# Memory attention in a decoder-layer kernel: head pairs over 64 rows each, values product with V as weights, probabilities normalised before it

## The chip, the core and the metric

The kernel runs one decoder layer on one NeuronCore of a Trainium2 chip. The metric is the device time of one execution in microseconds (us). Engines are named PE (TensorE, matrix products and transposes), DVE (VectorE), ACT (ScalarE), POOL (GpSimd) and SP (the engine that here only issues transfers). Each engine runs its own list of instructions in order; semaphores tie the lists together.

## The reference

The layer has 1024 tokens of width 1024, all float32. After two kinds of sequence mixing comes the output projection `w_out`, then memory attention, then a router and a mixture of experts. The change touches memory attention alone:

```python
h = rms_norm(x, norm_x)
q = rms_norm((h @ wq).reshape(B, S, 4, 64), q_norm) * 64 ** -0.5
k, v = split(rms_norm(mem, norm_mem) @ wkv)      # 256 memory rows, 4 heads of 64
p = softmax(einsum('bshd,bmhd->bhsm', q, rms_norm(k, k_norm)), axis=-1)
o = einsum('bhsm,bmhd->bshd', p, v).reshape(B, S, 256)
x = x + o @ wo
```

So each token has 4 rows of 256 probabilities, and an output of 256 numbers that `wo` (256 by 1024) turns into an addition to the residual stream.

## The kernel before

The kernel is a row of phases. The one that matters is `phase_mix`, from the output projection to the router's logits. It works on 8 tiles of 128 tokens. Each tile goes through six stages, A to F, and each stage is a transpose ("turn") of its input, an evacuation of the transposes by ACT, and a product:

- A: attention output times `w_out`, two halves of 512 columns; DVE adds them to the residual (`residual`), ACT sums the squares (`squares_A`), POOL raises to the power -1/2, DVE writes the normed `h1`.
- B: `h1` times `wq` (256 columns). ACT copies the result to `qraw`, DVE and POOL norm it to `qn`.
- C: scores. `qn` is transposed to two blocks of 128 rows, two heads in each. The keys `m.kmT` hold, for each block, head 0 with rows 64 to 127 zero and head 1 with rows 0 to 63 zero, side by side in 512 columns; so two products over 128 rows give the four heads. DVE takes the negated maximum `nm`, ACT writes the exponentials to `pr` and their sums to `den`.
- D: values. `pr` (unnormalised) is transposed, 8 blocks; each transposed block is the weights, 64 columns of V (`m.vm`) move, and 8 products give the output `ov` with tokens on the partitions. DVE scales it by `rden` (the reciprocal of `den`) into `om`.
- E: `om` is transposed (2 blocks, one turn), evacuated, and multiplied by `wo`; DVE adds both halves to the residual, ACT sums squares, POOL, then DVE writes the normed `h3`.
- F: `h3` times the router weights (36 columns); DVE adds the bias (`lg`), and `choose` picks group and experts by some 17 small operations.

The stages are pipelined over tiles by `AGE`: step st works on tile st-0 in A, st-1 in B, up to st-5 in F. There are 13 steps, 0 to 12. Within a step PE goes through `ORDER = "EFDCBA"`: it turns E, turns F, multiplies E, turns D, multiplies F, turns C, multiplies D, turns B, multiplies C, turns A, multiplies B, multiplies A. A product therefore always stands behind the next stage's turn. Two PSUM buffers `tp` take the transposes in rotation, and a turn waits until ACT has emptied the buffer that it wants.

ACT in each step: evacuates E, evacuates F, sums the squares of A (of the step before), evacuates D, evacuates C, sums the squares of E, evacuates B and A, then exponentials, then `qraw`. DVE in each step: reciprocal of `den` (for D), then the work of E, F, D, C, B in this order, then `choose`, and last the work of A: both halves of the residual, and `h1`, which is written only in the next step's time, since A's second half is the last product of a step and the squares follow it. The product of E waits for all of A's residual (the two share the PSUM buffers `pj`), and the product of B waits for `lg` of F (they share `qb`).

SP issues the loads of each tile (`load`), the store of `h3`, and behind the last `h3` the weights of experts 2 and 3. Step 2 is the first with C, step 3 the first with D, step 4 with E, step 5 with F; step 7 is the last with A, 8 with B, 9 with C, 10 with D, 11 with E.

Of the kernel before, what the change touches and what calls it, by code (L numbers as in the profile page):

```python
# [25 lines left out]
ALU = mybir.AluOpType  # L26
# [14 lines left out]
MH = 4  # L41
# [1139 lines left out]

AGE = dict(A=0, B=1, C=2, D=3, E=4, F=5)
ORDER = "EFDCBA"
TURNS = dict(A=2, B=2, C=1, D=2, E=1, F=2)


def phase_mix(nc, m, io):
# [8 lines left out]
    with ExitStack() as st:  # L1196
# [7 lines left out]
        h1, h3, junk = sb("xh1", [P, D]), sb("xh3", [P, D]), sb("xjunk", [P, D], BF16)  # L1204
        pr = sb("xpr", [P, MH, NMEM])
        big, e8, key, km = [sb("x" + n, [P, c]) for n, c in (("big", NE), ("e8", EG), ("key", EG), ("km", 1))]
        qraw, qn, q2, om = [sb("x" + n, [P, 256]) for n in "qraw qn q2 om".split()]
        turned_to = {X: sb("xT" + X, [P, n, P]) for X, n in dict(A=8, B=8, C=2, D=8, E=2, F=8).items()}
        nm, den, rden, stq, pwq = [sb("x" + n, [P, 4]) for n in "nm den rden stq pwq".split()]
        ssA, msA, rsA, ssE, msE, rsE = [sb("x" + n, [P, 1]) for n in "ssA msA rsA ssE msE rsE".split()]  # L1210
# [3 lines left out]
        qb, ov = ps("xqb"), ps("xov")  # L1214
        s = {n: sem("x_" + n) for n in (
            "w_in turned evac mmA mmB mmC mmD mmE mmF x1 x2 sqA sqE msA msE msB rsA rsE rsB h1 h3 h3out qraw qn nmax "
            "expd om lg chain late_in").split()}
        o_in = [sem("x_o0"), sem("x_o1")]
        ocv = m.oc_d.rearrange("(t p) d -> t p d", p=P)
        xv = io["x"].rearrange("(t p) d -> t p d", p=P)  # L1220
# [2 lines left out]
        with nc.Block() as block:  # L1223
# [30 lines left out]
            @block.tensor  # L1254
            def _(pe):
                def turn(X, t):
                    f = use[X, t]
                    src = dict(A=lambda k: o[t % 2][:, k * P:(k + 1) * P], B=lambda k: h1[:, k * P:(k + 1) * P],
                               C=lambda k: qn[:, k * P:(k + 1) * P],
                               D=lambda k: pr[:].rearrange("p h c -> p (h c)")[:, k * P:(k + 1) * P],  # L1260
                               E=lambda k: om[:, k * P:(k + 1) * P], F=lambda k: h3[:, k * P:(k + 1) * P])[X]
                    if X == "A":
                        pe.wait_ge(o_in[t % 2], 32 * (t // 2 + 1))
                    else:
                        ready, n = dict(B=(s["h1"], 1), C=(s["qn"], 1), D=(s["expd"], MH), E=(s["om"], 1), F=(s["h3"], 1))[X]
                        pe.wait_ge(ready, n * (t + 1))
                    for j in range(TURNS[X]):
                        if f + j >= 2:
                            pe.wait_ge(s["evac"], f + j - 1)
                        for k in range(4 if TURNS[X] == 2 else 2):  # L1270
                            last = nc.tensor.transpose(tp[(f + j) % 2][:, k * P:(k + 1) * P], src(4 * j + k),
                                                       m.c("ident"))
                        last.then_inc(s["turned"], 1)

                def dense(X, t, out, w, n, kt):
                    for k in range(kt):
                        last = nc.tensor.matmul(out, turned_to[X][:, k, :], w(k), start=k == 0, stop=k == kt - 1)  # L1277
                    last.then_inc(finished[X], 1)

                finished = dict(A=s["mmA"], B=s["mmB"], C=s["mmC"], D=s["mmD"], E=s["mmE"], F=s["mmF"])  # L1280

                def product(X, t):
                    pe.wait_ge(s["evac"], use[X, t] + TURNS[X])
                    if X in "AE":

                        first, second = (t, max(0, t - AGE["E"] + 1)) if X == "A" else (min(NT, t + AGE["E"]), t)
                        if first:
                            pe.wait_ge(s["x1"], 2 * first)
                        if second:
                            pe.wait_ge(s["x2"], 2 * second)  # L1290
                        w, kt = (m.w_out, KT) if X == "A" else (m.wo, 2)
                        for half in range(2):
                            dense(X, t, pj[half][:], lambda k: w[:, k, 512 * half:512 * half + 512], 512, kt)
                    elif X == "B":
                        f_before = max(0, t + AGE["B"] - AGE["F"] + 1)
                        if t:
                            pe.wait_ge(s["qraw"], t)
                        if f_before:
                            pe.wait_ge(s["lg"], min(NT, f_before))
                        dense(X, t, qb[:, 0:256], lambda k: m.wq[:, k, :], 256, KT)  # L1300
                    elif X == "F":
                        pe.wait_ge(s["w_in"], 64)
                        b_before = min(NT, t + AGE["F"] - AGE["B"])
                        pe.wait_ge(s["qraw"], b_before)
                        if t:
                            pe.wait_ge(s["lg"], t)
                        dense(X, t, qb[:, 0:36], lambda k: wr[:, k, :], 36, KT)
                    elif X == "C":
                        if t:
                            pe.wait_ge(s["expd"], MH * t)  # L1310
                        for a in range(2):
                            last = nc.tensor.matmul(sc[:, a * 512:(a + 1) * 512], turned_to[X][:, a, :],
                                                    m.kmT[:, a].rearrange("p a c -> p (a c)"), start=True, stop=True)
                        last.then_inc(s["mmC"], 1)
                    elif X == "D":
                        if t:
                            pe.wait_ge(s["om"], t)
                        for h in range(MH):
                            for k in range(2):
                                last = nc.tensor.matmul(ov[:, h * HD:(h + 1) * HD], turned_to[X][:, 2 * h + k, :],  # L1320
                                                        m.vm[:, k, h * HD:(h + 1) * HD], start=k == 0, stop=k == 1)
                        last.then_inc(s["mmD"], 1)

                pe.wait_ge(m.w_out_in, 48)
                for step in steps:
                    for k, (X, t) in enumerate(step):
                        turn(X, t)
                        if k:
                            product(*step[k - 1])
                    product(*step[-1])  # L1330

            @block.scalar
            def _(act):
                counts = dict(A=(s["mmA"], 2), B=(s["mmB"], 1), C=(s["mmC"], 1), D=(s["mmD"], 1), E=(s["mmE"], 2), F=(s["mmF"], 1))

                def evac(X, t):
                    f = use[X, t]
                    if t:
                        sm, n = counts[X]
                        act.wait_ge(sm, n * t)  # L1340
                    for j in range(TURNS[X]):
                        act.wait_ge(s["turned"], f + j + 1)
                        k = 4 if TURNS[X] == 2 else 2
                        nc.scalar.activation(turned_to[X][:, 4 * j:4 * j + k, :],  # L1344
                                             tp[(f + j) % 2][:, 0:k * P].rearrange("p (k q) -> p k q", k=k), ACT.Copy,
                                             scale=m.mqgain[:] if X == "C" else 1.0).then_inc(s["evac"], 1)

                def work(X, t):
# [3 lines left out]
                    elif X == "E":  # L1352
                        act.wait_ge(s["x2"], 2 * t + 2)
                        nc.scalar.activation(junk[:], m.x1[:, t, :], ACT.Square, accum_out=ssE[:]).then_inc(s["sqE"], 1)
                    elif X == "B":
                        act.wait_ge(s["mmB"], t + 1)
                        nc.scalar.activation(qraw[:], qb[:, 0:256], ACT.Copy).then_inc(s["qraw"], 1)
                    elif X == "C":
                        act.wait_ge(s["nmax"], t + 1)
                        for h in range(MH):  # L1360
                            nc.scalar.activation(pr[:, h, :], sc[:, h * NMEM:(h + 1) * NMEM], ACT.Exp,
                                                 bias=nm[:, h:h + 1], accum_out=den[:, h:h + 1]).then_inc(s["expd"], 1)

                def squares_A(st):

# [30 lines left out]
            def _(dve):  # L1396
# [31 lines left out]
                def work(X, t):  # L1428
# [21 lines left out]
                    elif X == "C":  # L1450
                        dve.wait_ge(s["mmC"], t + 1)
                        if t:
                            dve.wait_ge(s["expd"], MH * t)
                        nc.vector.tensor_reduce(nm[:], heads(sc[:], MH), AX.X, ALU.max, negate=True
                                ).then_inc(s["nmax"], 1)
                    elif X == "D":
                        dve.wait_ge(s["mmD"], t + 1)
                        if t:
                            dve.wait_ge(s["turned"], use["E", t - 1] + 1)
                        nc.vector.tensor_tensor(heads(om[:], MH), heads(ov[:, 0:256], MH),  # L1460
                                                bc(rden[:].unsqueeze(2), [P, MH, HD]), ALU.mult).then_inc(s["om"], 1)
                    elif X == "E":
                        residual(t, s["mmE"], s["x2"])
                        dve.wait_ge(s["sqE"], t + 1)
# [14 lines left out]
                for step in steps:  # L1479
                    for X, t in step:  # L1480
                        if X == "D":
                            dve.wait_ge(s["expd"], MH * (t + 1))
                            done(nc.vector.reciprocal(rden[:], den[:]))
                    todo = dict(step)
                    for X in "EFDCB":
                        if X in todo:
                            work(X, todo[X])
                    if "F" in todo:
# [535 lines left out]
```

## Time and profile before

| | |
|---|---|
| median of 3 runs | 1602.13 us (1602.12 to 1605.62) |
| profiled execution | 1602.32 us, of which the span is 1600.5 us |
| PE busy over the span | 1407.8 us (88%) |
| DVE, ACT, POOL busy | 564.3 us, 398.4 us, 203.1 us |
| `phase_mix` on PE | from 871.1 to 1147.2 us of the span |
| expert phase | until the end, its weights arriving at some 370 GB/s |

Times in the rows are microseconds from the start of the span. In a timeline row the first number is the start, the second the time from the start of the first to the end of the last instruction of the row, then engine, line, operation, what is written and read, shapes and count; in brackets stands the idle time of the engine ahead of it and what ended it. Consecutive products overlap by some 0.15 us, so the distance between two starts is what an operation costs PE. A float32 product is recorded as two MATMUL instructions, a transpose as one.

### The profile page before, as it was taken

The numbers are of one execution on the slowest core, as the hardware profiler recorded it, in microseconds if no ns is written. First come the engines' busy times: TensorE is split into PE (matmuls) and PEld (weight loads), VectorE is DVE, ScalarE is ACT, GpSimd is POOL, SyncE is SP. The second block draws the span as 40 slices with busy tenths as digits, with TensorE's granted clock in tenths as the row PEclk, the third lists the DMA queues.
The fourth block names the chain that finished last, engine by engine and source line by source line (L and its number), as shares of the span: only waits on it lengthen the run. The fifth ranks groups of instructions, "written<-read, shape, count | busy, mean of one in ns | idle before, by whom it ended". The sixth has DMA issues, their size and how long they took to land. (4 is left out here: it accounts for less than half of the span.)

```text
span 1600.5 us, 16935 instructions
## 1 busy us (share of the span) xinstructions
PE 1407.8 (88%) x6098; PEld 868.7 (54%) x6118; DVE 564.3 (35%) x1130; ACT 398.4 (25%) x974; POOL 203.1 (13%) x250
## 2 busy tenths in 40 slices
PE   6999999999866699999995799998549999999980
PEld 2555555555445587888874455655424444444430
DVE  1323432234363357555452122444531111111115
ACT  1111111111115445544441122323101111111110
POOL 1121211122110021110000000000011111111104
PEclk9999999999987669999997999999669999999995
DMA  9311100112086211100503001110518999999938
GB/s 367 103 38 53 53 27 27 53 40 66 1 296 237 74 33 42 39 2 27 224 7 122 27 27 40 53 40 27 180 57 278 372 368 371 372 366 371 368 136 315
DMA packets 126916, 227.96 MB, mean 142 GB/s; under 512 B 6272, under 2 KB 82304, under 8 KB 126720
## 3 DMA queue, kind: packets, MB, share of 16 engines
q1 hardware_dynamic: 118640, 197.17, 35.1%
q0 software_dynamic: 7056, 25.69, 4.2%
q10 hardware_dynamic: 1152, 4.19, 0.8%
q8 instruction: 43, 0.70, 0.2%
q14 instruction: 25, 0.20, 0.0%
HBM read 185.09 MB, written 41.94 MB: 142 GB/s over the span
## 5 line engine op out<-in xcount | busy, mean ns | idle before, releaser
L437 PE MATMUL pj<-arena,xT 128*128 128x512 f32 (+1 forms) x768 | 315.3, 564 | 15.2 <-DMA gcol<-in_gcol 15.2
L1719 PE MATMUL egu<-arena,exT 128*128 128x512 f32 x512 | 228.1, 599 | 1.2 <-issue 1.2
L437 PEld LDWEIGHTS pj<-arena,xT 128*128 128x128 f32 x768 | 143.3, 191 | 156.7 <-issue 136.3
L1719 PEld LDWEIGHTS egu<-arena,exT 128*128 128x128 f32 x512 | 95.8, 192 | 110.7 <-issue 110.2
L1118 DVE TENSOR_REDUCE anm<-asc 128x1 f32<-128x640 f32 (+7 forms) x128 | 90.6, 708 | 124.1 <-PE asc L1022 123.4
L1079 ACT ACTIVATE ap<-asc,anm 128x640 f32<-128x640 f32 (+7 forms) x128 | 89.8, 701 | 159.6 <-DVE anm L1118 149.3
L1707 PE MATMUL eyp<-arena,ehT 128*128 128x512 f32 x256 | 115.2, 593 | 1.1 <-ACT ehT L1750 1.1
L1277 PE MATMUL xpj<-arena,xTA 128*128 128x512 f32 x256 | 112.8, 599 | 0.7 <-ACT xTA L1344 0.7
L228 ACT ACTIVATE raw<-pj,xr 128x512 f32<-128x512 f32 (+1 forms) x48 | 31.4, 655 | 300.0 <-PE pj L437 300.0
L1777 DVE TENSOR_TENSOR eh<-esg,egu 128x256 f32<-128x256 f32 x32 | 13.5, 421 | 220.7 <-ACT esg L1756 220.7
L1033 PE MATMUL atp<-early,ap 128*128 128x128 f32 x528 | 84.5, 285 | 5.1 <-ACT apT L1090 4.4
L1048 PE MATMUL aov<-vs,apT 128*128 128x64 f32 x576 | 77.4, 281 | 6.1 <-DVE arena L1132 3.7
L1277 PEld LDWEIGHTS xpj<-arena,xTA 128*128 128x128 f32 x256 | 49.2, 193 | 59.7 <-issue 58.3
L1048 PEld LDWEIGHTS aov<-vs,apT 128*128 128x128 f32 x576 | 72.6, 199 | 11.2 <-ACT apT L1090 8.2
L1707 PEld LDWEIGHTS eyp<-arena,ehT 128*128 128x128 f32 x256 | 46.1, 190 | 47.2 <-issue 45.9
L362 DVE TENSOR_TENSOR inT<-in,early 128x512 f32<-128x512 f32 x16 | 11.1, 692 | 152.7 <-PE in L476 152.5
L1033 PEld LDWEIGHTS atp<-early,ap 128*128 128x128 f32 x528 | 59.2, 147 | 9.6 <-issue 7.2
L1048 PE MATMUL aov<-vw,apT 128*128 128x64 f32 x480 | 63.8, 276 | 0.0
L1048 PEld LDWEIGHTS aov<-vw,apT 128*128 128x128 f32 x480 | 62.4, 201 | 0.0
L1756 ACT ACTIVATE esg<-egu 128x256 f32<-128x256 f32 x32 | 12.3, 384 | 200.8 <-PE egu L1719 200.8
L437 PE MATMUL in<-arena,xT 128*128 128x512 f32 x128 | 56.2, 592 | 0.0
L1404 DVE TENSOR_TENSOR x<-x,xpj 128x512 f32<-128x512 f32 x32 | 22.0, 687 | 92.0 <-PE xpj L1277 91.6
(317 smaller groups left out, 1940.5 us busy)
## 6 DMA issues: line engine op xcount, KB each, us to landing
arena<-in_w_gate SPq DMA_DIRECT2D x32, 1024.0 KB, 7.4
arena<-in_w_up SPq DMA_DIRECT2D x32, 1024.0 KB, 9.7
arena<-in_w_down SPq DMA_DIRECT2D x32, 1024.0 KB, 11.5
y_d<-ey SPq DMA_DIRECT2D x32, 512.0 KB, 9.6
arena<-in_w_in SPq DMA_DIRECT2D x6, 2048.0 KB, 18.2
y_d<-arena SPq DMA_DIRECT2D x2, 4096.0 KB, 18.6
x<-in_x ACTq DMA_DIRECT2D x8, 512.0 KB, 3.8
xT<-in_xT SPq DMA_DIRECT2D x8, 512.0 KB, 4.0
```

What stands on the lines that cost most here:

```text
L228: nc.scalar.activation(raw[:, c, 0:n], src[:, 0:n], ACT.Copy, scale=xr[:]).then_inc(s["raw"], 1)
L437: last = nc.tensor.matmul(dst[:, 0:n], xT[i % 2][:, k, :], w[c][:, k, :], start=k == 0, stop=k == KT - 1)
L1033: last = nc.tensor.transpose(tp[f % 2][:, b * P:(b + 1) * P], probs[u % 2][:, (k + b) * P:(k + b + 1) * P], m.c("ident"))
L1048: last = nc.tensor.matmul(ov[branch][:, h * HD:(h + 1) * HD], pT[u % 2][:, b, :], v[:, at:at + HD], start=b == 0, stop=b == n - 1)
L1079: nc.scalar.activation(probs[u % 2][:, 0:n * P], sc[u % 2][:, 0:n * P], ACT.Exp, bias=nmax[:, u % 4:u % 4 + 1], accum_out=den[i % 2][:, br ...
L1118: nc.vector.tensor_reduce(nmax[:, u % 4:u % 4 + 1], sc[u % 2][:, 0:n * P], AX.X, ALU.max, negate=True).then_inc(s["nmax"], 1)
L1277: last = nc.tensor.matmul(out, turned_to[X][:, k, :], w(k), start=k == 0, stop=k == kt - 1)
L1404: nc.vector.tensor_tensor(m.x1[:, t, c], m.x1[:, t, c], pj[half][:], ALU.add).then_inc(mark, 1)
L1707: last = nc.tensor.matmul(yp[half][:], hT[:, c, :], m.down[k][:, c, 512 * half:512 * half + 512], start=c == 0, stop=c == 1)
L1719: last = nc.tensor.matmul(gu[k % 2][:], xT[k % 2][:, c, :], m.gateup[k][:, c, :], start=c == 0, stop=c == KT - 1)
L1756: nc.scalar.activation(sg[k % 2][:], gu[k % 2][:, 0:FF], ACT.Silu).then_inc(s["silu"], 1)
L1777: nc.vector.tensor_tensor(h[k % 2][:], sg[k % 2][:], gu[k % 2][:, FF:2 * FF], ALU.mult).then_inc(s["h"], 1)
```

## The change

The tile's exponentials are divided by their sum before they are transposed: behind the reciprocal, DVE multiplies all of `pr` (128x1024) by `rden`, and the turn of D now waits for that (`probs`), no longer for the exponentials (`expd`). The scores are four products over 64 rows and 256 columns, one for each head; the even head uses rows 0 to 63 of the array, the odd one rows 64 to 127, and `place` puts them in different PSUM banks. The values product has 64 columns of V as weights and the transposed probabilities (128 columns) moving; the even head writes PSUM partitions 0 to 63, the odd one 64 to 127. So `ov` is the transposed output already: ACT copies it in one operation to `turned_to["E"]` (semaphore `oT`), the turn of E and its two transposes are gone (`TURNS["E"]` is 0), and so is the scaling of `om`.

```diff
-TURNS = dict(A=2, B=2, C=1, D=2, E=1, F=2)
+TURNS = dict(A=2, B=2, C=1, D=2, E=0, F=2)
...
+        place = lambda h: h % 2 * 2 + h // 2
...
-                        ready, n = dict(B=(s["h1"], 1), C=(s["qn"], 1), D=(s["expd"], MH), E=(s["om"], 1), F=(s["h3"], 1))[X]
-                        pe.wait_ge(ready, n * (t + 1))
+                        pe.wait_ge(dict(B=s["h1"], C=s["qn"], D=s["probs"], F=s["h3"])[X], t + 1)
...
-                    pe.wait_ge(s["evac"], use[X, t] + TURNS[X])
+                    if X == "E":
+                        pe.wait_ge(s["oT"], t + 1)
+                    else:
+                        pe.wait_ge(s["evac"], use[X, t] + TURNS[X])
...
-                        for a in range(2):
-                            last = nc.tensor.matmul(sc[:, a * 512:(a + 1) * 512], turned_to[X][:, a, :],
-                                                    m.kmT[:, a].rearrange("p a c -> p (a c)"), start=True, stop=True)
+                        for h in range(MH):
+                            r = slice(HD * (h % 2), HD * (h % 2) + HD)
+                            last = nc.tensor.matmul(sc[:, place(h) * NMEM:(place(h) + 1) * NMEM],
+                                                    turned_to[X][r, h // 2, :], m.kmT[r, h // 2, h % 2, :],
+                                                    start=True, stop=True)
...
-                            pe.wait_ge(s["om"], t)
-                        for h in range(MH):
+                            pe.wait_ge(s["oT"], t)
+                        for a in range(MH // 2):
                             for k in range(2):
-                                last = nc.tensor.matmul(ov[:, h * HD:(h + 1) * HD], turned_to[X][:, 2 * h + k, :],
-                                                        m.vm[:, k, h * HD:(h + 1) * HD], start=k == 0, stop=k == 1)
+                                for h in (2 * a, 2 * a + 1):
+                                    r = slice(HD * (h % 2), HD * (h % 2) + HD)
+                                    last = nc.tensor.matmul(ov[r, a * P:(a + 1) * P], m.vm[:, k, h * HD:(h + 1) * HD],
+                                                            turned_to[X][:, 2 * h + k, :], start=k == 0, stop=k == 1)
...
-                        turn(X, t)
+                        if TURNS[X]:
+                            turn(X, t)
...
+                    if X == "E":
+                        act.wait_ge(s["mmD"], t + 1)
+                        nc.scalar.activation(turned_to[X][:], ov[:, 0:256].rearrange("p (k q) -> p k q", k=2),
+                                             ACT.Copy).then_inc(s["oT"], 1)
...
-                    elif X == "D":
-                        dve.wait_ge(s["mmD"], t + 1)
-                        if t:
-                            dve.wait_ge(s["turned"], use["E", t - 1] + 1)
-                        nc.vector.tensor_tensor(heads(om[:], MH), heads(ov[:, 0:256], MH),
-                                                bc(rden[:].unsqueeze(2), [P, MH, HD]), ALU.mult).then_inc(s["om"], 1)
...
                             done(nc.vector.reciprocal(rden[:], den[:]))
+                            nc.vector.tensor_tensor(pr[:], pr[:], bc(rden[:].unsqueeze(2), [P, MH, NMEM]),
+                                                    ALU.mult).then_inc(s["probs"], 1)
                     todo = dict(step)
-                    for X in "EFDCB":
+                    for X in "EFCB":
```

## Rows read from the trace of the kernel before

**Rows 1.** Windows: start and end, length, then busy time of each engine, clock, DMA.
```profile
871.10:1147.20 276.10, 254.78 (x1024) 157.80 (x1024) 95.09 (x232) 77.85 (x184) 16.94 (x24) 0.95 0.14 52
```

**Rows 2.** Timeline of PE in step 5.
```profile
995.37 0.38 PE L1271 MATMUL xtp<-early,xom 128*128 128x128 f32 x2
...
996.78 3.60 PE L1277 MATMUL xpj<-arena,xTE 128*128 128x512 f32 x8
1000.21 1.04 PE L1271 MATMUL xtp<-early,xpr 128*128 128x128 f32 x8
...
1005.66 1.88 PE L1312 MATMUL xsc<-kmT,xTC 128*128 128x512 f32 x4
...
1008.25 3.62 PE L1277 MATMUL xqb<-arena,xTB 128*128 128x256 f32 x16
1011.71 13.90 PE L1277 MATMUL xpj<-arena,xTA 128*128 128x512 f32 x32
```

**Rows 3.** Timeline of DVE and ACT in step 5, before and during the turns.
```profile
995.64 0.69 DVE L1404 TENSOR_TENSOR x<-x,xpj 128x512 f32<-128x512 f32 x1 [6.18 <-PE xpj L1277]
...
997.47 1.05 ACT L1351 ACTIVATE xjunk<-x 128x1024 bf16<-128x1024 f32 x1
...
999.59 1.28 DVE L1438 SCALAR_TENSOR_TENSOR xh<-x,xrsA,xgx 128x1024 f32<-128x1024 f32 x1 [0.72 <-POOL xrsA L1393]
1000.79 0.17 DVE L1483 RECIPROCAL xrden<-xden 128x4 f32<-128x4 f32 x1
...
1003.68 1.05 ACT L1354 ACTIVATE xjunk<-x 128x1024 bf16<-128x1024 f32 x1
...
1005.80 2.03 DVE L1473 SCALAR_TENSOR_TENSOR xh<-x,xrsE,xgf 128x1024 f32<-128x1024 f32 x1 [0.72 <-POOL xrsE L1393]
1007.65 0.20 DVE L1477 TENSOR_TENSOR lg<-xqb,xbr 128x36 f32<-128x36 f32 x1
```

**Rows 4.** Groups of DVE by form: a float32 tensor_tensor of 1024 columns elsewhere.
```profile
L1167 DVE TENSOR_TENSOR aqlo<-aq,aqhi 128x1024 fp32r<-128x1024 f32 x1 | 1.2, 1226 | 7.1 <-ACT aqhi L1085 7.1
```

**Rows 5.** Timeline of PE at 53 us: 8 products over 64 rows, 4 over 128.
```profile
51.19 1.88 PE L437 MATMUL pj<-arena,xT 128*128 128x512 f32 x4
53.00 1.16 PE L476 MATMUL in<-rqT,rkT 64*128 64x128 f32 x16
54.10 1.16 PE L482 MATMUL stp<-raw,rk 128*128 128x128 f32 x8
```

**Rows 6.** Timeline of PE in step 3.
```profile
942.31 1.04 PE L1271 MATMUL xtp<-early,xpr 128*128 128x128 f32 x8
...
945.47 2.00 PE L1320 MATMUL xov<-vm,xTD 128*128 128x64 f32 x16
```

**Rows 7.** Timeline of PE in step 4: the turn of E, and the values product.
```profile
967.97 0.38 PE L1271 MATMUL xtp<-early,xom 128*128 128x128 f32 x2
...
972.97 1.90 PE L1320 MATMUL xov<-vm,xTD 128*128 128x64 f32 x16
```

**Rows 8.** Timeline of PE in step 2, behind a wait.
```profile
918.75 1.97 PE L1271 MATMUL xtp<-early,xh 128*128 128x128 f32 x8 [4.09 <-DVE xh L1438]
920.52 3.62 PE L1312 MATMUL xsc<-kmT,xTC 128*128 128x512 f32 x4
```

**Rows 9.** Windows of PE alone: start and end, length, busy, clock, DMA.
```profile
918.75:924.00 5.25, 5.25 (x13) 0.50 0.00 0
```

**Rows 10.** Timeline of PE and DVE in steps 8 to 11.
```profile
1098.19 3.69 PE L1277 MATMUL xqb<-arena,xTB 128*128 128x256 f32 x16 [0.43 <-DVE lg L1477]
...
1101.72 0.38 PE L1271 MATMUL xtp<-early,xom 128*128 128x128 f32 x2
...
1108.33 0.18 DVE L1483 RECIPROCAL xrden<-xden 128x4 f32<-128x4 f32 x1
...
1118.39 5.30 PE L1277 MATMUL xpj<-arena,xTE 128*128 128x512 f32 x8
...
1129.70 0.69 PE L1271 MATMUL xtp<-early,xom 128*128 128x128 f32 x2 [1.62 <-DVE xom L1460]
```

More of the change, by code:

```diff
@@ L1206, in phase_mix @@
         big, e8, key, km = [sb("x" + n, [P, c]) for n, c in (("big", NE), ("e8", EG), ("key", EG), ("km", 1))]
-        qraw, qn, q2, om = [sb("x" + n, [P, 256]) for n in "qraw qn q2 om".split()]
+        qraw, qn, q2 = [sb("x" + n, [P, 256]) for n in "qraw qn q2".split()]
         turned_to = {X: sb("xT" + X, [P, n, P]) for X, n in dict(A=8, B=8, C=2, D=8, E=2, F=8).items()}
@@ L1216, in phase_mix @@
             "w_in turned evac mmA mmB mmC mmD mmE mmF x1 x2 sqA sqE msA msE msB rsA rsE rsB h1 h3 h3out qraw qn nmax "
-            "expd om lg chain late_in").split()}
+            "expd probs oT lg chain late_in").split()}
+        place = lambda h: h % 2 * 2 + h // 2
         o_in = [sem("x_o0"), sem("x_o1")]
@@ L1260, in turn @@
                                D=lambda k: pr[:].rearrange("p h c -> p (h c)")[:, k * P:(k + 1) * P],
-                               E=lambda k: om[:, k * P:(k + 1) * P], F=lambda k: h3[:, k * P:(k + 1) * P])[X]
+                               F=lambda k: h3[:, k * P:(k + 1) * P])[X]
                     if X == "A":
@@ L1360, in work @@
                         for h in range(MH):
-                            nc.scalar.activation(pr[:, h, :], sc[:, h * NMEM:(h + 1) * NMEM], ACT.Exp,
-                                                 bias=nm[:, h:h + 1], accum_out=den[:, h:h + 1]).then_inc(s["expd"], 1)
+                            at = place(h)
+                            nc.scalar.activation(pr[:, h, :], sc[:, at * NMEM:(at + 1) * NMEM], ACT.Exp,
+                                                 bias=nm[:, at:at + 1], accum_out=den[:, h:h + 1]).then_inc(s["expd"], 1)
                 def squares_A(st):
```

## The prediction

> **What bounds the kernel now.** I read the page first: PE is busy 1407.8 of 1600.5 us, and the stretch that the change touches is `phase_mix`. Then the windows: between 871.1 and 1147.2 us PE is busy 254.8 of 276.1 us, DVE only 95.1 [rows 1]. So inside this stretch PE sets the time wherever it has no gap, and a gap of PE is a loss. The timeline of PE shows step 5 (steps 6 and 7 repeat it) as a chain without gaps: from 995.37 until A's product, which starts at 1011.71 and takes 13.90, of which 0.17 overlap with what follows; 30.07 us [rows 2]. The timeline of the other engines shows how near they come. At the start of a step, DVE is still busy with A of the step before: residual at 995.64, squares on ACT at 997.47, `h1` from 999.59, and only then, at 1000.79, the reciprocal of `den` [rows 3]. Further on, `lg` ends at 1007.85 and the product of B, which waits for it, starts at 1008.25 [rows 2, 3]: 0.40 us of slack. In step 8, where A's turn no longer stands between, B does wait 0.43 us for `lg` [rows 10]. These two places decide the case.
>
> What follows `phase_mix` (route, experts) begins behind the last `h3`, the loads of experts 2 and 3 too. It moves as a block, so each us won or lost here is one of the total.
>
> **The change part by part.** Times are from the start of a step, that is from the end of A's product; step 5 starts at 995.37.
>
> *Scores.* Two products of 512 columns cost PE 1.72 us (their record of 1.88 less the 0.16 of overlap) [rows 2]. Now there are four of 256. Serially they cost what B's eight of 256 cost by half: (1011.71-1008.25)/2 = 1.73 us, no gain [rows 2]. Whether two run at once is shown elsewhere in this trace: 8 products over 64 rows, alternating between halves and banks, take 54.10-53.00 = 1.10 us, 0.137 each, where the 4 over 128 rows behind them take 0.99 (1.16 less the overlap), 0.248 each [rows 5]. That ratio of 0.55 gives 0.95 us. Bounds 0.87 and 1.73 (no overlap); I take 0.95, the nearest row having the same arrangement: 0.8 us less.
>
> *Values.* 8 products of 64 moving columns cost about 1.75 us (record 1.90 to 2.00) [rows 6, 7]. Now 8 of 128 columns with 64 weight columns: one after the other 8 x 0.248 = 1.98, side by side as in the 64-row case 8 x 0.137 = 1.10 [rows 5]. No row shows two halves of the output written at once, so both ends stay; I take 1.2: 0.5 less (bounds 0.7 less, 0.25 more). Together with the scores about 1.3 us of PE a step; the range is 0.25 more to 1.55 less.
>
> The first product over 64 rows starts at 53.00, and the ones before it, four instructions from 51.19 at 0.43 us each, are through at 52.91: 0.1 us is lost at the switch. The Trainium skill (TensorEngine Tiling, "Key Properties") says that changing the tiling mode drains TensorE. The row agrees with a small drain. Four switches a step, into and out of either product, would by that row be 0.4 us; if the 1.10 us above hold part of it, less. I take 0.1 off the gain: s = 1.2 us a step.
>
> *Turn of E.* Two transposes go, 0.22 us of PE (0.38 less the overlap) [rows 2]. ACT's copy of `ov` replaces its evacuation of E, same size. It can run during A's product of the step before, since the values product is long over, so ACT is 0.4 us earlier at the squares of A. In steps 9 to 11, where no A covers, the copy stands behind the exponentials.
>
> *Scaling of `om`* goes: 0.42 us of DVE, behind `lg` and so mostly off the path; in the last steps it was on it ([rows 10]: a wait of 1.62 us that `om` ended).
>
> *Normalisation.* This is the expensive part. A float32 tensor_tensor of 1024 columns takes 1.23 us on DVE [rows 4]. It stands behind the reciprocal, thus behind `h1` of the step before, and the turn of D waits for it. Before, the turn of D waited for exponentials that were made ahead of A's product. The chain in step 5: squares at 2.10 (997.47 [rows 3]), now 0.4 earlier, 1.70; `h1` at 4.22 becomes 3.82; the reciprocal at 5.42 becomes 5.02; the product 5.22 to 6.45; the turn of D at 6.5. PE is ready for it earlier: it turns F, starts the product of E at about 1.0 (when A's residual is there, 0.27+0.69 [rows 3]), needs 3.43 for it (996.78 to 1000.21 [rows 2]) and stands idle from 4.45 to 6.5: 2.05 us. Before, the turn of D began at 4.84, so all behind it moves by 1.66.
>
> *What stands behind it.* The turn of C comes behind the turn of D, ACT squares E behind the evacuation of C (8.31, 1003.68), DVE writes `h3` (10.43, 1005.80) and `lg` (ends 12.48) [rows 3]. This whole chain moves by 1.66 and is of ACT and DVE work that the change doesn't shorten: `lg` ends at 14.14, and B starts at 14.28 with the signal. PE itself would be there at 12.88 + 1.66 - 1.2 = 13.3. So in steps 5 to 7 nothing of the gain on PE survives, and each becomes 14.28 - 12.88 = 1.40 us longer: **4.2 us**. In step 8 B was already waiting for `lg` [rows 10], so it moves with the chain, 1.66: **1.7 us**. The copy behind, the maximum, the exponentials and `choose` all still fit under A's 13.73 us.
>
> *Step 3* has no E or F to cover. The turn of D stood at 0 (942.31), the values product at 3.16 (945.47) [rows 6]. Now: squares at 1.0, right behind the residual (0.27+0.69), `h1` 2.12 later and the reciprocal 1.20 after that, the distances of step 5 [rows 3], 4.3; normalised at 5.76, turn of D 5.82, its evacuations to 7.6, values product 7.7. That is 4.5 later, less s = 3.3. *Step 4* has no F: the turn of D, at 5.82 again, now stands ahead of the product of E, so E waits too. The values product stood at 5.00 (972.97 less 967.97) [rows 7]; now 5.82 + 0.88 + 3.43 + 0.22 = 10.35: 5.35 later, less s = 4.15.
>
> *Clock.* Behind an idle PE of 4.09 us, the granted clock was 0.50 for 5.25 us, which is the lower of the two levels, 1.2 and 2.4 GHz [rows 8, 9]. There the eight transposes took 1.77 us (920.52 less 918.75) instead of 0.88 (1.04 less the overlap), and the scores, recorded with 3.62, twice their 1.88 [rows 8, 2]: 2.6 us. Steps 3 and 4 now have idle times of 5.8 us each. In step 3 part of the slow stretch passes in waits for evacuations: +1.5. In step 4 turn and product of E are slowed in full: +2.6. Step 3 **4.8 us**, step 4 **6.8 us**.
>
> *Step 2* gains: its scores run at the low clock and halve, but the low clock then lasts into what follows: **-1.0 us**.
>
> *Steps 9 to 11.* In step 9 DVE first norms q and runs `choose`; the reciprocal stands at 6.61 (1108.33 less 1101.72) [rows 10]. So the normalised probabilities come at 8.0, and the turn of D moves from 4.85, where it has stood in step 5 too, to 8.1. The squares, `h3`, the maximum and the exponentials follow it, and the product of E of step 10 (16.67 before, 1118.39 from 1101.72 [rows 10]) comes at 19.45, +2.8. Then the removed turn of E and `om` give 0.9 back before E of step 11: +1.9. The idle time of 3.7 us lowers the clock for turn D and F, up to 2.6; I take 2.0. **3.9 us**.
>
> Sum: -1.0 + 4.8 + 6.8 + 4.2 + 1.7 + 3.9 = 20.4 us. On the profiled execution, 1602.3, which is 0.2 above the median: about **1622.5 us**.
>
> **The rivals.**
> 1. *The clock falls in the steady steps too* (5 to 8). For it: at 1129.70, behind only 1.62 idle us, two transposes took 0.69 where they take 0.38 at the full clock [rows 10, 2], so the lower level; the work ahead of it was light (turns, 36 and 64 columns), and my gap of 2.05 us is followed by a turn and the 36-column product of F. Against it: the gap stands right behind E's dense product, and steps with 0.43 us of gap kept the clock. Turn of D and product of F would take twice their 0.88 and 1.7, all ahead of the `lg` chain: 2.6 x 4 = 10.4 more: 1633.
> 2. *Nothing runs side by side*: s is -0.3. The steady steps hide it (PE at 14.8 against 14.28: +0.5), steps 3 and 4 lose 1.5 each, step 2 its 1.0: 20.4 + 4 + 1.5 = 26: 1628. Rows 5 speak against it for the scores, nothing does for the values.
> 3. *No idling cost*: the clock stays up in steps 3, 4 and 9 or the waits are met sooner. 20.4 - 6.1 = 14.3: 1617.
> 4. *Faster*: the normalisation stays hidden, and PE's savings show. Its place is the wait of the turn of D; it decides from the point where the probabilities are ready before PE leaves E's product, at 4.45 instead of 6.45, and at 0 in step 3. Then six steps give 1.2 + 0.22 and step 2 1.0, about -9: 1593. For it: DVE has long idle stretches under A's product. Against it: the order on DVE puts the reciprocal behind `h1`, as the row at 1000.79 shows [rows 3].
>
> **How the numbers follow.** The forecast has 0.50, rival 1 0.22, rival 2 0.08, rival 3 0.14, rival 4 0.04, and 0.02 for a change of no size. All but the last two are slower by more than 0.3% (4.8 us, about what can be told from no change). Range 1612 to 1636: below, rival 3 with the best s and a shorter chain; above, rival 1 with a little of rival 2.
>
> **What would show it.** In the profile after: PE idle ahead of `xtp<-xpr` and released by DVE `xpr`, some 2 us in steps 5 to 8 and 5.5 to 6 in steps 3 and 4; a DVE group of 8 with 1.2 us; scores at 0.95 and values at 1.2 us of PE; B's product released by `lg` in steps 5 to 8; the granted clock at 0.5 behind the gaps of 3 and 4; a step of 31.5 us instead of 30.1. It is wrong if the turn of D finds its probabilities ready, or if B's product starts before 14 us in a steady step.

## The result, and the profile after

The changed kernel takes 1622.59 us (median of 4, 1621.72 to 1627.38), against 1603.88 us (median of 4) of the kernel before on the same chip: a ratio of 1.0116, 95% interval 1.0089 to 1.0144. It is slower: by 18.7 us between the medians and by 19.4 us between the two profiled executions, where 20.4 were forecast. The four runs of the kernel before lie between 1602.12 and 1612.65 us, so a total can't tell a few microseconds.

The profiled execution has a span of 1619.9 us, 19.4 more than before. The page's part 1, the busy time of each engine, shows next to nothing of that:

```profile
PE 1408.4 (87%) x6134; PEld 867.4 (54%) x6134; DVE 568.1 (35%) x1130; ACT 397.4 (25%) x974; POOL 204.1 (13%) x250
```

PE is busy for 0.6 us more than before, and the sum hides two things: products that take less, and others that run at half the clock. One has to look at a step. The timeline of PE in step 5, to be laid beside [rows 2]:

```profile
1004.85 1.04 PE L1271 MATMUL xtp<-early,xh 128*128 128x128 f32 x8
1005.91 3.67 PE L1277 MATMUL xpj<-arena,xTE 128*128 128x512 f32 x8
1011.27 1.09 PE L1271 MATMUL xtp<-early,xpr 128*128 128x128 f32 x8 [1.68 <-DVE xpr L1491]
1012.20 1.87 PE L1277 MATMUL xqb<-xwr,xTF 128*128 128x36 f32 x16
...
1014.25 1.09 PE L1327 MATMUL xov<-xTD,vm 128*64 128x128 f32 x16
1015.28 1.10 PE L1271 MATMUL xtp<-early,xh 128*128 128x128 f32 x8
1016.30 1.13 PE L1316 MATMUL xsc<-kmT,xTC 64*128 64x256 f32 x8
1017.37 1.09 PE L1271 MATMUL xtp<-early,xo 128*128 128x128 f32 x8
1019.10 3.69 PE L1277 MATMUL xqb<-arena,xTB 128*128 128x256 f32 x16 [0.64 <-DVE lg L1484]
```

Where there was no gap, there are two now. The turn of D waits 1.68 us for the probabilities, and the product of B 0.64 us for `lg`. Between them the new products do what they should: start to start the values take 1.03 us (1.73 before) and the scores 1.07 (1.72). The step, from 1004.85 to the end of A's product, is 31.50 us long, against 30.07.

DVE in the same step, to be laid beside [rows 3], shows what the turn of D waits for:

```profile
1008.58 1.28 DVE L1451 SCALAR_TENSOR_TENSOR xh<-x,xrsA,xgx 128x1024 f32<-128x1024 f32 x1 [0.71 <-POOL xrsA L1406]
1009.78 0.17 DVE L1490 RECIPROCAL xrden<-xden 128x4 f32<-128x4 f32 x1
1009.99 1.22 DVE L1491 TENSOR_TENSOR xpr<-xpr,xrden 128x1024 f32<-128x1024 f32 x1
1011.13 1.40 DVE L1417 TENSOR_TENSOR x<-x,xpj 128x512 f32<-128x512 f32 x2
...
1016.90 2.02 DVE L1480 SCALAR_TENSOR_TENSOR xh<-x,xrsE,xgf 128x1024 f32<-128x1024 f32 x1 [0.72 <-POOL xrsE L1406]
1018.76 0.19 DVE L1484 TENSOR_TENSOR lg<-xqb,xbr 128x36 f32<-128x36 f32 x1
```

The exponentials were there since the step before: ACT ended them at 991.50, 13 us ahead of this step. But the multiplication stands behind `h1` of the A of the step before, which ends only 5 us into the step.

In steps 3, 4 and 9 the wait is longer, and the clock falls behind it. The timeline of PE at these places, to be laid beside [rows 6, 7], and then the windows (start and end, length, busy, granted clock, DMA):

```profile
946.17 1.97 PE L1271 MATMUL xtp<-early,xpr 128*128 128x128 f32 x8 [5.65 <-DVE xpr L1491]
...
976.71 1.97 PE L1271 MATMUL xtp<-early,xpr 128*128 128x128 f32 x8 [5.65 <-DVE xpr L1491]
978.47 5.00 PE L1277 MATMUL xpj<-arena,xTE 128*128 128x512 f32 x8
...
1126.06 1.97 PE L1271 MATMUL xtp<-early,xpr 128*128 128x128 f32 x8 [3.48 <-DVE xpr L1491]
1127.82 3.47 PE L1277 MATMUL xqb<-xwr,xTF 128*128 128x36 f32 x16
```
```profile
946.20:951.20 5.00, 4.90 (x31) 0.56 0.00 0
976.70:981.70 5.00, 4.99 (x13) 0.54 0.01 3
1126.00:1131.00 5.00, 4.94 (x24) 0.50 0.01 3
1075.30:1080.00 4.70, 4.70 (x38) 0.67 0.00 0
```

Behind 5.65, 5.65 and 3.48 us of idling PE comes back at about 0.5, the lower of its two levels. The last window is in step 7, behind a gap of 1.75 us: there the clock fell too, while it held in steps 5, 6 and 8 behind gaps of 1.68 to 1.75 us.

Step by step, from the two timelines (a step goes from the end of A's product to the next, step 8 to the end of B's, the last line from there to the last product of F):

```
            before   after   difference   forecast
step 2       28.03   27.42      -0.6        -1.0
step 3       25.65   30.53      +4.9        +4.8
step 4       27.41   33.96      +6.6        +6.8
steps 5-7    90.22   95.32      +5.1        +4.2
step 8       16.12   17.78      +1.7        +1.7
steps 9-     41.86   47.66      +5.8        +3.9
sum                            +23.4       +20.4
```

The other 4 us of the difference lie outside: step 2 begins 1.3 us earlier than before, and what follows the last product of F takes 454.3 us, not 456.9. Behind the same unchanged code, `phase_mix` began anywhere between 868.8 and 878.4 us in the runs of this case. So the total of one execution carries several us that are not the change's, and I compare the stretch from the start of step 2 to the start of the last product of F: 229.3 us before, 252.7 after. Every stretch and step below is likewise read from one profiled execution.

### The profile page after: what moved, and what is told of

It reads as the page before. It is cut to its first block and busy times, and to the rows that moved or that the text cites. A ratio compares the mean times of both kernels' runs of the same rounds, so it can differ in the third digit from the quotient of the medians.

```text
span 1619.9 us, 16964 instructions
## 1 busy us (share of the span) xinstructions
PE 1408.4 (87%) x6134; PEld 867.4 (54%) x6134; DVE 568.1 (35%) x1130; ACT 397.4 (25%) x974; POOL 204.1 (13%) x250
```

## The experiments

**1. The normalisation at another place.** Everything of the change stays, only DVE's order differs:

```diff
                 for step in steps:
-                    for X, t in step:
-                        if X == "D":
-                            dve.wait_ge(s["expd"], MH * (t + 1))
-                            done(nc.vector.reciprocal(rden[:], den[:]))
-                            nc.vector.tensor_tensor(pr[:], pr[:], bc(rden[:].unsqueeze(2), ...
...
                             work(X, todo[X])
+                            if X == "C":
+                                (the same four lines, for this tile)
```

> The changed kernel, with the reciprocal and the multiplication of the probabilities moved on DVE from the start of the next step to right behind the maximum of C, so that they run when the exponentials are done and ahead of B's norm and of the choice of experts; all else as in the change. My theory (the loss is the wait of D's turn for a normalisation queued behind h1 of the step before): PE's gap ahead of the turn of D goes in every step, the clock stays up in steps 3, 4 and 9, the product of B waits for lg at about 12.2 us of a steady step, so 29.4 us a steady step; 27 us less than the changed kernel, about 1595 us, which is 7 less than before. Rival (the loss comes from the side-by-side products or the copy of the transposed output): the gap goes, but some 15 us or more of the 20 stay, 1615 or more.

Measured: 1598.18 us, ratio to before 0.9945 (0.9917 to 0.9973). The stretch is 225.8 us, 26.9 less than with the change. In the timeline of PE in step 5 the first gap is gone, the second one is as large as it was:

```profile
1002.17 3.67 PE L1277 MATMUL xpj<-arena,xTE 128*128 128x512 f32 x8
1005.68 1.04 PE L1271 MATMUL xtp<-early,xpr 128*128 128x128 f32 x8
...
1013.45 3.69 PE L1277 MATMUL xqb<-arena,xTB 128*128 128x256 f32 x16 [0.64 <-DVE lg L1484]
```

A steady step is 29.60 us (29.4 expected), so moving these two DVE instructions takes away the whole loss: the stretch is 3.5 us shorter than that of the kernel before, and the rival falls. By the medians the gain over the change is 24.4 us, where 27 were expected. Step 3 missed: 25.96 us, where I reckon 24.3 from its shorter products. This is experiment 8's question.

**2. The normalisation alone**, on the kernel before:

```diff
-                        ready, n = dict(..., D=(s["expd"], MH), ...)[X]
+                        ready, n = dict(..., D=(s["probs"], 1), ...)[X]
...
-                        nc.vector.tensor_tensor(heads(om[:], MH), heads(ov[:, 0:256], MH), bc(rden...), ALU.mult)...
+                        nc.vector.tensor_copy(om[:], ov[:, 0:256]).then_inc(s["om"], 1)
...
                             done(nc.vector.reciprocal(rden[:], den[:]))
+                            nc.vector.tensor_tensor(pr[:], pr[:], bc(rden[:].unsqueeze(2), ...).then_inc(s["probs"], 1)
```

> The kernel before, with one part of the change alone: the probabilities are multiplied by the reciprocal at the start of the step and the turn of D waits for that; the scaling of om becomes a plain copy of the same size. Scores, values and the turn of E stay as before. My theory: the whole loss is here, and none of PE's savings, so it is slower than the changed kernel: the turn of D at 6.9 us of a step, steady steps 31.9 us, steps 3 and 4 some 6 and 8 us longer than before, together 27 us over the kernel before, about 1629 us. Rival (half of the loss is in the product forms): 1612 or less.

Measured: 1650.68 us, ratio 1.0286 (1.0233 to 1.0339), stretch 274.0 us. It is slower than the change, as expected, but by 22 us more than I gave it; in the stretch it loses 44.7 us to the kernel before, where I gave 27. Step 5 is 32.2 us (31.9 expected) with the turn of D at 6.90 us, as expected; steps 6 and 7 are 37.1 and 37.5, and step 8 is 20.9 where it was 16.1. The timeline of PE in step 6:

```profile
1052.38 1.09 PE L1271 MATMUL xtp<-early,xpr 128*128 128x128 f32 x8 [1.89 <-DVE xpr L1483]
1053.31 2.75 PE L1277 MATMUL xqb<-xwr,xTF 128*128 128x36 f32 x16
1055.86 0.67 PE L1271 MATMUL xtp<-early,xqn 128*128 128x128 f32 x2
1056.32 3.52 PE L1320 MATMUL xov<-vm,xTD 128*128 128x64 f32 x16
1059.63 1.91 PE L1271 MATMUL xtp<-early,xh 128*128 128x128 f32 x8
1061.34 3.37 PE L1312 MATMUL xsc<-kmT,xTC 128*128 128x512 f32 x4
```

The gap is 1.89 us, and from the product of F on the work behind it takes up to twice its time: the values start to start 3.31 us instead of 1.73. This is the rival of the prediction in which the clock falls in the steady steps: here it came true in steps 6, 7 and 8, three of the four.

**3. The wide scores put back into the change.**

```diff
-        place = lambda h: h % 2 * 2 + h // 2
+        place = lambda h: h
...
-                        for h in range(MH):   (four products over 64 rows)
+                        for a in range(2):    (two products over 128 rows)
```

> The changed kernel with the scores as before (two products over 128 rows and 512 columns in place of four over 64 rows), all else changed. My theory (in steps 5 to 8 the time of PE between the turn of D and the product of B is free, since B waits for lg): the scores take 1.72 us of PE instead of 1.07, but steps 5 to 8 stay within 0.15 us of their lengths in the changed kernel, and only steps 2, 3 and 4 lose 0.65 each: about 2 us slower, 1624.5. Rival (each us of PE counts): 8 steps of 0.65, 5.2 us slower.

Measured: 1628.94 us, ratio to before 1.0134 (1.0076 to 1.0191), stretch 255.2 us, 2.6 more than the change. Steps 5 and 6 are 31.51 and 31.58 us, in the change 31.50 and 31.57: the 0.65 us of PE that the narrow scores save there are worth nothing, since B waits for `lg` in any case. The other lengths missed what I expected. Steps 3 and 4 are 1.1 and 0.6 us longer than in the change, but step 2 is 0.9 shorter: its wide scores, recorded with 2.43 us where they took 3.62 in the kernel before, see the clock rise in their middle. Step 7 is 34.4 and step 8 19.8, both with a low clock behind a gap of the same 1.75 us, so neither the stretch nor the total is a measure here; the total by itself, 6.35 us above the change, would have spoken for the rival, and only steps 5 and 6 speak against it.

**4. PE kept busy during the wait**, in the change:

```diff
                 def turn(X, t):
                     f = use[X, t]
+                    if X == "D":
+                        if t:
+                            pe.wait_ge(s["oT"], t)
+                        for n in range({0: 12, 1: 12, 6: 8}.get(t, 0)):
+                            nc.tensor.matmul(ov[:, 256:512], m.c("ident"), m.wq[:, n % KT, :], start=True, stop=True)
```

> The changed kernel with products that nothing reads put ahead of the turn of D in step 3 (12), step 4 (12) and step 9 (8): 256 columns each, some 0.43 us, written to an unused part of the PSUM bank of the values. They fill PE's wait for the probabilities and nothing else is changed. My theory (the waits of 5.65 us and 3.48 us lower the clock, and the low clock costs some 6 us of the 20): the granted clock stays at 1.00 behind them, turn D takes 0.9 us instead of 1.8, E's product of step 4 3.45 instead of 4.84, and the kernel is 5 to 6 us faster than the changed one, about 1617. Rival (the products that follow are held up by waits anyway): under 2 us.

Measured: 1621.97 us, ratio to before 1.0115 (1.006 to 1.0169); the stretch is 246.2 us, 6.5 less than the change. The total alone would not have told it from nothing, and the expected 1617 was missed by the median; the stretch is that of the fastest of the four runs, 1616.52 us. Timeline of PE in step 4:

```profile
970.00 5.34 PE L1263 MATMUL xov<-arena,early 128*128 128x256 f32 x24
975.81 1.09 PE L1276 MATMUL xtp<-early,xpr 128*128 128x128 f32 x8 [0.47 <-DVE xpr L1496]
976.74 3.60 PE L1282 MATMUL xpj<-arena,xTE 128*128 128x512 f32 x8
```

Twelve products without a reader end the wait 0.47 us early, and the turn takes 1.09 and not 1.97, E's product 3.60 and not 5.00. The turn itself begins at 5.81 us of the step, as in the change (5.82), so what is won is won behind the wait, by the clock alone. Steps 3 and 4 and the stretch from step 9 on are 1.7, 2.2 and 3.5 us shorter, 7.4 in all, somewhat more than expected. Where nothing was filled, step 7 came out 0.7 shorter (31.58, its clock having held) and step 8 1.5 longer, its clock having fallen. The edit also puts a wait for `oT` ahead of every turn of D but the first; in steps 5 to 8 the gap ahead of that turn is 1.73 to 1.79 us, in the change 1.68 to 1.75.

**5 and 6. The second wait.** DVE writes `lg` behind the residual of E, ahead of `h3`:

```diff
                         residual(t, s["mmE"], s["x2"])
+                        if t:
+                            work("F", t - 1)
                         dve.wait_ge(s["sqE"], t + 1)
...
-                        if X in todo:
+                        if X in todo and not (X == "F" and "E" in todo):
```

Once on experiment 1, once on the changed kernel as it is.

> The kernel with the early normalisation, and besides DVE writes lg (the logits that the product of B waits for) right behind the residual of E, ahead of h3, not behind it. My theory (with the wait for the probabilities gone, lg is the next wall, 0.64 us ahead of B in steps 5 to 7 and 1.61 in step 8): these waits go, a steady step is 28.95 us instead of 29.60, and the stretch from the start of step 2 to the last product of F is 3.5 us shorter than with the early normalisation alone, 222.3 us against 225.8. Rival (something else is late next, A's turn or the squares of E): less than 1 us.

> The changed kernel itself (normalisation at the start of the step, behind h1) with lg ahead of h3. My theory (in the changed kernel two waits stand in a row: the turn of D for the probabilities, 1.7 us, and B for lg, 0.64 us): only the second goes, the gap ahead of the turn of D stays at 1.7 us, a steady step is 30.9 us instead of 31.5, the stretch from step 2 to the last F 249 us instead of 252.7. Rival (lg is the whole of the loss in the steady steps): 30.1 us or less a steady step.

Measured for the first: 1593.09 us, ratio to before 0.9934 (0.9907 to 0.9961), steady step 28.72 us, stretch 222.4 us (222.3 expected). For the second: 1621.27 us, ratio 1.0112 (1.0072 to 1.0152), steady step 30.64 to 30.69 us, stretch 248.0 us (249 expected). The timeline of PE in step 6 of the second:

```profile
1041.98 1.09 PE L1271 MATMUL xtp<-early,xpr 128*128 128x128 f32 x8 [1.75 <-DVE xpr L1493]
...
1048.07 1.09 PE L1271 MATMUL xtp<-early,xo 128*128 128x128 f32 x8
1049.00 3.62 PE L1277 MATMUL xqb<-arena,xTB 128*128 128x256 f32 x16
```

The wait for the probabilities stays at 1.75 us, the one for `lg` is gone: two walls, one behind the other. With both away (experiment 5) no wait of PE is left in a steady step, and the step is what PE needs.

**7. The narrow scores alone**, on the kernel before:

```diff
+        place = lambda h: h % 2 * 2 + h // 2
...
-                        for a in range(2):
-                            last = nc.tensor.matmul(sc[:, a * 512:(a + 1) * 512], turned_to[X][:, a, :], ...
+                        for h in range(MH):
+                            r = slice(HD * (h % 2), HD * (h % 2) + HD)
+                            last = nc.tensor.matmul(sc[:, place(h) * NMEM:(place(h) + 1) * NMEM], turned_to[X][r, h // 2, :], ...
...   (ACT's exponentials read each head where place puts it)
```

> The kernel before with one part of the change alone: the scores as four products over 64 rows. My theory (B's product was 0.4 us from waiting for lg already in the kernel before, of which the signal takes some 0.14): the scores take 1.07 us of PE instead of 1.72, but a steady step gets only 0.28 us shorter, 29.8 us, since B then waits for lg. Rival (PE alone sets a step): 0.65 us shorter, 29.4.

Measured: 1602.12 us, ratio 0.9989 (0.9963 to 1.0015): no difference. A steady step is 29.88 to 29.90 us, 0.18 less than before, where PE saves 0.65. The timeline of PE in step 6, and the product of B in step 8:

```profile
1034.43 1.05 PE L1272 MATMUL xtp<-early,xh 128*128 128x128 f32 x8
1035.40 1.14 PE L1314 MATMUL xsc<-kmT,xTC 64*128 64x256 f32 x8
1036.47 1.09 PE L1272 MATMUL xtp<-early,xo 128*128 128x128 f32 x8
1037.64 3.69 PE L1278 MATMUL xqb<-arena,xTB 128*128 128x256 f32 x16
...
1097.40 3.69 PE L1278 MATMUL xqb<-arena,xTB 128*128 128x256 f32 x16 [1.08 <-DVE lg L1481]
```

From the scores to A's turn it is 1.07 us, but B starts 1.17 us behind that turn, which needs 0.93 where nothing waits (experiment 5): the rest is the wait for `lg`. In step 8 that wait is 1.08 us and was 0.43 [rows 10], so it has grown by just the 0.65 that PE saves. And step 3 is 28.4 us, longer than the 25.7 of before, at a low clock.

**The order of the values products**, on experiment 5:

```diff
-                            for k in range(2):
-                                for h in (2 * a, 2 * a + 1):
+                            for h in (2 * a, 2 * a + 1):
+                                for k in range(2):
```

> The kernel of the early normalisation and early lg, with the values products of one head behind each other (even, even, odd, odd) in place of alternating between the two halves of the output. Same products, same results. If two products run at once only when neighbours in the list write different halves, the sixteen instructions take more than their 1.03 us: half of them follow one of their own half, 0.11 us each, so up to 1.4 to 1.75 us, and the steady step is up to 0.7 us longer than 28.95. Rival (the queue finds the pair by itself, or the two loads of weights hide it): 1.03 to 1.1 us and no change.

Measured: 1594.26 us, ratio 0.9928 (0.9904 to 0.9951). Timeline of PE in step 5:

```profile
1008.50 1.14 PE L1327 MATMUL xov<-xTD,vm 128*64 128x128 f32 x16
1009.58 1.09 PE L1271 MATMUL xtp<-early,xh 128*128 128x128 f32 x8
```

1.08 us in place of 1.03, and a step of 28.77 instead of 28.72. My expectation of up to 0.7 us failed; neighbours of one half hardly hold each other up. Each product is recorded as two instructions, so even the alternating order may have neighbours of one half, and why these cost so little isn't settled by this.

**8. The early waits of PE filled**, on experiment 5:

```diff
                     f = use[X, t]
+                    for n in range({("B", 0): 9, ("B", 1): 9, ("C", 1): 3}.get((X, t), 0)):
+                        nc.tensor.matmul(ov[:, 256:512], m.c("ident"), m.wq[:, n % KT, :], start=True, stop=True)
```

> The kernel with early normalisation and early lg, with products that nothing reads in three further waits of PE: 9 ahead of the turn of B in step 1 and in step 2 (gaps of 4.31 and 4.09 us), 3 ahead of the turn of C in step 3 (1.73 us), 256 columns each. Theory (behind these gaps PE runs at half its clock in steps 1 to 3, which is why step 3 is 26.0 us there and not the 24.3 that its shorter products give): the clock stays at 1.00, step 1 is about 1.7 us shorter, step 2 (27.6 us) 2.9 and step 3 (26.0) 1.6 shorter, some 6 us in all, about 1587. Rival (step 3 is long for another reason, an evacuation or h1): it stays within 0.3 us of 26.0.

Measured, on another chip: 1594.49 us where some 1587 were expected, ratio to before 0.9914 (0.988 to 0.9948); step 1 24.0 us instead of 25.8, step 2 24.7 instead of 27.6, step 3 24.7 instead of 26.0, from there on the same as experiment 5 to 0.03 us up to step 8. The timeline of PE in step 3, first of experiment 5, then of this one:

```profile
947.60 0.41 PE L1271 MATMUL xtp<-early,xqn 128*128 128x128 f32 x2 [1.73 <-ACT xTD L1356]
947.99 1.66 PE L1327 MATMUL xov<-xTD,vm 128*64 128x128 f32 x16
949.58 1.97 PE L1271 MATMUL xtp<-early,xh 128*128 128x128 f32 x8
```
```profile
945.98 1.46 PE L1260 MATMUL xov<-arena,early 128*128 128x256 f32 x6
947.88 0.41 PE L1273 MATMUL xtp<-early,xqn 128*128 128x128 f32 x2 [0.44 <-ACT xTD L1358]
948.27 1.09 PE L1329 MATMUL xov<-xTD,vm 128*64 128x128 f32 x16
949.58 1.09 PE L1273 MATMUL xtp<-early,xh 128*128 128x128 f32 x8 [0.21 <-DVE xh L1453]
```

So the rival falls, and 1.3 of the 1.7 us by which step 3 of experiments 1 and 5 was too long came from the clock; 0.4 are left, in which PE still waits 0.44 and 0.21 us. The three waits were filled at once, so which of them gave step 3 its clock is not told apart. The stretch is 218.4 us. Against experiment 5 the medians say nothing (1594.5 and 1593.1), the intervals overlap; that it is faster is shown for these steps, not for the total.

## Why the prediction was right

- *The turn of D.* Forecast at 6.5 us of a step behind 2.05 us of idling; measured at 6.42 (1011.27) behind 1.68, since the product of E starts at 1.06 and its record overlaps what was counted as idle. The mechanism is shown by experiment 1, its price by 1 and 2.
- *The chain to `lg`.* Forecast: B at 14.28, step 1.40 longer. Measured: 14.25, and 1.43 and 1.50 longer in steps 5 and 6. Experiments 3 and 7 show that PE's savings don't count behind this wait, 5 and 6 that it is a wall of its own.
- *Scores and values.* Forecast 0.95 and 1.2 us, measured 1.07 and 1.03, together 1.35 us saved where I took 1.3. The rival in which nothing runs at once is out. Off for switching I took 0.1, and that was too little: the turns beside the new products take longer, start to start 0.35 us for the turn of C instead of 0.26, 1.02 for the turn of B instead of 0.88, 0.93 for the turn of A (experiment 5) instead of 0.87. From the turn of C to the product of B it is 4.39 us (experiment 5) where it was 5.46, so 1.07 of the 1.35 are left where I took 1.2. With the narrow scores alone the turn ahead of them takes 0.97 (experiment 7). The Trainium skill (TensorEngine Tiling, "Key Properties") says that a change of tiling mode drains TensorE; these figures agree with a small drain at each switch, but no run here separates it from anything else that a switch may cost.
- *The clock* in steps 3, 4 and 9, forecast at 6.1 us in all: filling the waits took 7.4 us off these steps (experiment 4).
- *Too small* were two terms, and both are the clock. Steps 9 to the end came to 5.8 us, not 3.9. The timeline of PE in steps 10 and 11, the products of E, first after, then the second of them before (the first is in [rows 10]):

```profile
1139.76 6.35 PE L1277 MATMUL xpj<-arena,xTE 128*128 128x512 f32 x8 [2.30 <-ACT xTE L1351]
...
1153.41 4.58 PE L1277 MATMUL xpj<-arena,xTE 128*128 128x512 f32 x8
```
```profile
1131.88 4.05 PE L1277 MATMUL xpj<-arena,xTE 128*128 128x512 f32 x8
```

E's product of step 10 starts 5.1 us later than before (4.8 forecast with the clock). The 0.9 us that the removed turn of E was to give back did come: from the end of this product to the start of E's next one it is 7.30 us, and was 8.19. But the two products of E take 1.05 and 0.53 us longer than before, at a granted clock of 0.57 and 0.78 where they had 0.67 and 0.88, and the forecast has no such term: it took the low clock to end in step 9. In step 7 the clock fell too, 0.7 us more; experiment 2 has it in three steps of the four. The rival in which the clock falls in the steady steps is thus real; in the profiled run of the change it took one step of the four. Together the stretch was forecast 3 us too short, and the rest of the program happened to be 4 us shorter in the profiled run: that the total agreed to 1 us is partly luck.
- *Rival 4*, the faster kernel, gave 9 us for a normalisation that stays hidden. That alone gives 3.5 us of the stretch (experiment 1), since B still waits for `lg`; with that wait away too it is 6.9 (experiment 5).

The version to keep is experiment 5: all products of the change, the normalisation behind the exponentials, `lg` ahead of `h3`. It beats the kernel before by 0.7% (0.9934, 0.9907 to 0.9961), and the change as given by 1.8% by the two ratios.

## What to carry to other kernels

Work moved to an engine with much idle time is free only if it stands in that engine's list ahead of the idle time. Before adding an instruction, ask which one is ahead of it and when that one ends; here 1.22 us on an engine with 35% load cost 26.9 us of the stretch, and the same instruction earlier in DVE's list, behind the maximum of C, left PE no wait for it in any step. In a pipeline where PE has no gaps, look how much slack the nearest wait has before counting PE's savings: 0.65 us saved gave 0.18. And compare the steps, not the totals, when code ahead of the change moves the total by several us.

## What the runs showed of the hardware

- Products over half the rows each, or with half the output columns each, run side by side. Four of 256 columns over 64 rows take 1.07 us, and the two of 512 over 128 rows that they replace 1.72. Eight of 128 columns with 64 weight columns take 1.03 us; one after another, at the rate of B's eight of 256 columns (3.46 us), they would take an estimated 1.73. The order within the pairs matters little (1.08 us).
- The transposes next to such products take 0.05 to 0.14 us longer for a group of eight: 0.97 instead of 0.88 us ahead of the narrow scores (experiment 7), 1.02 between narrow values and narrow scores.
- The granted clock fell behind gaps as short as 1.7 to 1.9 us when turns and narrow products followed them, in some executions of a step and not in others of equal shape: step 7 of the changed kernel took 32.25 us, and 31.58 in experiment 4, where step 8 took 19.3 and not 17.8. The forecast counted with it behind the long gaps alone and kept the other case as a rival.
- In step 3 a gap of 1.73 us kept the clock in the kernel before and lost it in the four kernels with narrow scores that have this gap (experiments 1, 5, 7 and the order of the values products). In experiment 7 the 14 us of PE's work ahead of the gap are the same as in the kernel before, so the work just ahead of it doesn't tell the two apart, and what does is open. With the waits of steps 1 to 3 filled the clock held.
